# Second layer's queries, keys and values token-major in chunks of 512 columns, norm and rotation along the free dimension, output units of two groups interleaved

### What is the reference?

```python
CHUNK, SWA_Q_HEADS, SWA_KV_HEADS, SWA_HEAD_DIM = 64, 32, 4, 64

def rms_norm(x, g):
    xf = x.astype(jnp.float32)
    y = xf * lax.rsqrt(jnp.mean(xf * xf, axis=-1, keepdims=True) + EPS)
    return (y * g.astype(jnp.float32)).astype(x.dtype)

def swa_mixer(h, w_in, q_g, k_g, sinks, w_out):          # h: (1, 256, 2048), w_in: (2048, 2560)
    b, s, _ = h.shape
    pos = jnp.arange(s)
    proj = h @ w_in
    q, k, v = jnp.split(proj, [SWA_Q, SWA_Q + SWA_KV], axis=-1)
    q = rope(rms_norm(q.reshape(b, s, SWA_Q_HEADS, SWA_HEAD_DIM), q_g), pos)
    k = rope(rms_norm(k.reshape(b, s, SWA_KV_HEADS, SWA_HEAD_DIM), k_g), pos)
    v = v.reshape(b, s, SWA_KV_HEADS, SWA_HEAD_DIM)
    o = sliding_window_sink_attention(q, k, v, sinks)    # softmax over 2 chunks of 64 keys and a sink
    return o.reshape(b, s, SWA_Q) @ w_out

# rope: x1, x2 = the halves of each head; (x1*cos - x2*sin, x2*cos + x1*sin)
```

### What was edited?

Keys and values become one chunk of 512 columns, and the queries four; a chunk is eight units, the activations are the stationary side and the result is token-major, as in the first layer. The mean square is a reduction along the free dimension, the norm is one scalar_tensor_tensor per 128 tokens, and the rotation uses tables with the gain and the swap of halves folded in. Then a chunk is transposed on TensorE (wqt) and copied out by ScalarE (wqe). The norm of chunk c stands at slot 8c+7, its rotation at 8c+8 and 8c+9, its transposes at 8c+10, and its four attention units start in the four slots from 8c+11. Twelve output units, six of the first and six of the second group of columns, stand in the slots behind the projection. The score banks are 4 and 5 in turn, and all PV products use bank 7.

```diff
         OUT_EARLY = 4
-        SWA_OUT_EARLY = 3
+        SWA_OUT_EARLY = 12
+        FOX_ORDER = [(g, j) for g in range(4) for j in range(8)]
+        SWA_ORDER = [(g, j) for g in (0, 1) for j in range(6)] + [(g, j) for g in (0, 1) for j in (6, 7)] + FOX_ORDER[16:]
...
-                steps += steps_of(slot, before)
-                if i < SWA_GROUPS:
-                    if slot % 4 == 3:
-                        steps.append(("evac", FOX_N + 1 + i))
-                    steps.append(("unit", U_SWA + 8 + slot, "q", i, slot % 4))
-                elif slot - 4 * SWA_GROUPS in (1, 3, 5):
-                    n = (1, 3, 5).index(slot - 4 * SWA_GROUPS)
-                    steps.append(("unit", U_SWA_OUT + n, "o", 0, n))
-                steps += steps_of(slot, after)
+            steps = []
+            for slot in range(8 * SWA_CHUNKS + SWA_OUT_EARLY):
+                first, later = [], []
+                for c in range(1, SWA_CHUNKS):
+                    for i in range(4):
+                        u, at = 4 * (c - 1) + i, slot - (8 * c + 11 + i)
+                        first += {1: [("ex2", u)], 2: [("pn2", u)], 4: [("oh2", u)]}.get(at, [])
+                        later += {0: [("S2", u)], 2: [("PT2", u)], 3: [("PV2", u)]}.get(at, [])
+                steps += [s for kind in ("oh2", "pn2", "ex2") for s in first if s[0] == kind]
+                if slot < 8 * SWA_CHUNKS:
+                    steps.append(("unit", U_SWA + slot, "W", slot // 8, slot % 8))
+                else:
+                    n = slot - 8 * SWA_CHUNKS
+                    steps.append(("unit", U_SWA_OUT + n, "o") + SWA_ORDER[n])
+                steps += {0: [("xt", 2, 3), ("prep", 2, 3)], 1: [("rot", 0)], 2: [("sum", 2)], 4: [("rcol", 2)]}.get(slot, [])
+                c, at = divmod(slot - 7, 8)
+                if 0 <= c < SWA_CHUNKS:
+                    steps += {0: [("wsq", c), ("wrd", c), ("wln", c), ("wqn", c)], 1: [("wr1", c)], 2: [("wr2", c)],
+                              3: [("wqt", c), ("wqe", c)]}.get(at, [])
+                if slot == 8:
+                    steps.append(("wv", 0))
+                steps += [s for kind in ("PV2", "PT2", "S2") for s in later if s[0] == kind]
             return steps
 
-        def group_steps(u, kind, n, g, j, last):
-
-            steps = []
-            if j == last:
-                steps.append(("res", n, g, u))
-            steps.append(("unit", u, kind, g, j))
-            if n <= 3 and j == last:
-                steps.append(("ss", n, g))
-            if n <= 3 and j == 0 and g:
-                steps += [("xt", n, g - 1), ("prep", n, g - 1)]
+        def border_steps(units, n, last):
+
+            steps, waiting = [], None
+            for u, kind, g, j in units:
+                if j == last:
+                    steps.append(("res", n, g, u))
+                steps.append(("unit", u, kind, g, j))
+                if n <= 3 and waiting is not None:
+                    steps += [("xt", n, waiting), ("prep", n, waiting)]
+                    waiting = None
+                if n <= 3 and j == last:
+                    steps.append(("ss", n, g))
+                    waiting = g
             return steps
 
         def out_plan(base, first, n):
-            return [s for i in range(first, OUT_UNITS) for s in group_steps(base + i, "o", n, i // 8, i % 8, 7)]
+            order = FOX_ORDER if n == 1 else SWA_ORDER
+            return border_steps([(base + i, "o") + order[i] for i in range(first, OUT_UNITS)], n, 7)
...
         def unit_bank(u):
 
-            return 2 + u % 4
+            return 4 + u % 2
...
         def group_bank(kind, g):
 
             if kind in "QKV":
                 return 2 * ((3 * g + "QKV".index(kind)) % 2)
+            if kind == "s":
+                return (2, 0, 2, 6)[g]
             return 6 if kind == "o" and g == 3 else 2 * (g % 2)
 
+        def swa_tile(c):
+
+            return 4 if c == 0 else 8
...
-            for n in range(4 * SWA_GROUPS):
-                u = U_SWA + 8 + n
-                load(u, rows(swa_in, 4 * (n % 4), 4, 256 * (n // 4), 256), u % RAW)
-            for n in range(OUT_UNITS):
-                load(U_SWA_OUT + n, rows(swa_w_out[0], 2 * (n % 8), 2, 512 * (n // 8), 512), (U_SWA_OUT + n) % RAW)
+            sp.dma_start(swa_tab[:, :, :, :].rearrange("p a t d -> p (a t d)"), consts[:, col["cos"][0]:col["sin"][1]]).then_inc(s_land, 16)
+            for n in range(8 * SWA_CHUNKS):
+                c0 = 512 * (n // 8 - 1) if n >= 8 else D
+                load(U_SWA + n, rows(swa_in, 2 * (n % 8), 2, c0, 512), (U_SWA + n) % RAW)
+            for n, (g, j) in enumerate(SWA_ORDER):
+                load(U_SWA_OUT + n, rows(swa_w_out[0], 2 * j, 2, 512 * g, 512), (U_SWA_OUT + n) % RAW)
             ffn_loads(1)
 
...
-                elif kind == "evac":
-                    b = norm_bank(n)
-                    act.wait_ge(unit_done, norm_last(n) + 1)
-                    if n > 0:
-                        act.wait_ge(v_qn, n)
-                    act.activation(qs[:, :, :], ps[:, b:b + 2, 0:T], ACT.Copy).then_inc(a_half, 1)
-                elif kind == "sqs":
-                    act.wait_ge(v_qs, n + 1)
-                    act.activation(sq[:, :, :], qs[:, :, :], ACT.Square).then_inc(a_sq, 1)
...
+                elif kind == "wsq":
+                    b, w = group_bank("W", n), SWA_D * swa_tile(n)
+                    act.wait_ge(unit_done, U_SWA + 8 * n + 8)
+                    act.wait_ge(a_rc, 2)
+                    act.wait_ge(a_ss, 12)
+                    if n:
+                        act.wait_ge(w_rd, n)
+                    for t in range(TT):
+                        last = act.activation(sqj[:, t, 0:w], ps[:, b + t, 0:w], ACT.Square, scale=rcol[:, t:t + 1])
+                    last.then_inc(w_sq, 1)
+                elif kind == "wln":
+                    h = TT * swa_tile(n)
+                    act.wait_ge(w_rd, n + 1)
+                    act.activation(lnw[:, 0:h], ssw[:, 0:h], ACT.Ln, bias=eps[:, 0:1], scale=1.0 / SWA_D).then_inc(w_ln, 1)
+                    act.wait_ge(w_ln, n + 1)
+                    if n:
+                        act.wait_ge(w_qn, n)
+                    act.activation(rw[:, :, 0:swa_tile(n)], lnw[:, 0:h].rearrange("p (t h) -> p t h", t=TT), ACT.Exp,
+                                   scale=-0.5).then_inc(w_rk, 1)
+                elif kind == "wqe":
+                    act.wait_ge(w_qt, n + 1)
+                    if n == 0:
+                        act.wait_ge(g_zero, 2)
                         kzp = kz[:, :, :, :].rearrange("p (f h) a t -> p f h a t", h=2)
                         for half in range(2):
-                            src = qn[SWA_D * half:SWA_D * half + SWA_D, 0, :, :]
+                            src = ps[SWA_D * half:SWA_D * half + SWA_D, 0, :].rearrange("p (f t) -> p f t", f=2)
                             act.activation(kzp[0:SWA_D, :, half, 0, :], src, ACT.Copy)
                             last = act.activation(kzp[SWA_D:P, :, half, 1, :], src, ACT.Copy)
                         last.then_inc(a_kz, 1)
-                    act.wait_ge(p_ssq, n + 1)
-                    act.activation(lnb[:, :, :], ps[:, 7, :].rearrange("p (f t) -> p f t", f=2), ACT.Ln,
-                                   bias=eps[:, 0:1]).then_inc(a_ln, 1)
-                    act.wait_ge(a_ln, n + 1)
-                    act.activation(rb[:, :, :], lnb[:, :, :], ACT.Exp, scale=-0.5).then_inc(a_rk, 1)
-                elif kind == "evac_v":
-                    act.wait_ge(unit_done, v_last(n) + 1)
-                    b = proj_banks(v_last(n))
+                    else:
+                        for g in (2 * n - 2, 2 * n - 1):
+                            if g >= 2:
+                                act.wait_ge(s_s, 2 * g - 2)
+                            act.activation(q_chunks(g).rearrange("p c f t -> p f c t"),
+                                           ps[:, group_bank("W", n) + g % 2, :].rearrange("p (f c t) -> p f c t", f=2, t=CHUNK),
+                                           ACT.Copy).then_inc(w_qe, 1)
+                elif kind == "wv":
+                    act.wait_ge(unit_done, U_SWA + 8)
                     act.wait_ge(a_rc, 2)
+                    act.wait_ge(g_zero, 2)
+                    act.wait_ge(w_qn, 1)
                     for t in range(TT):
                         act.activation(vb[:, 2 * t, :, SWA_D:2 * SWA_D],
-                                       ps[:, b, T * t:T * (t + 1)].rearrange("p (h d) -> p h d", d=SWA_D),
+                                       ps[:, t, T:2 * T].rearrange("p (h d) -> p h d", d=SWA_D),
                                        ACT.Copy, scale=rcol[:, t:t + 1]).then_inc(a_vw, 1)
                     act.wait_ge(a_vw, 2)
...
                     tt(bt[:, g4, 0, :], bt[:, g4, 1, :], causal, ALU.add)
                     tt(bt[:, g4, 2, :], bt[:, g4, 2, :], causal, ALU.add).then_inc(v_bm, 1)
-                elif kind == "evac":
```

(160 more changed lines are left out.)

156 lines of the change are left out of this document (27 added, 129 removed).

### What does the profiler show before the change?

How to read it: one execution, slowest core, us unless ns; L and a number is a source line. 1 busy time by engine, 2 the same in 40 slices (tenths; PEclk the granted TensorE clock), 3 DMA queues, 4 the chain that set the end, 5 groups by cost and what they waited for, 6 DMA issues and landing times.

```text
span 2162.1 us, 30206 instructions
## 1 busy us (share of the span) xinstructions
PE 2132.1 (99%) x11040; PEld 1818.2 (84%) x11040; DVE 1306.2 (60%) x1573; ACT 1021.8 (47%) x1339; POOL 3.9 (0%) x9
## 2 busy tenths in 40 slices
PE   7999999999999999999999998999999999999999
PEld 6888888888888888888888886888888888888887
DVE  5655565567676676644445674556666766664443
ACT  5544554544444444443445664454444444443332
POOL 0000000000000000000000000000000000000000
PEclk9999999999999999999999998999999999999999
DMA  7655555665656666566665432566666666666665
GB/s 226 210 169 171 165 171 172 184 190 180 194 176 201 184 186 192 174 207 192 188 197 179 137 118 60 188 174 197 189 185 190 179 194 183 194 190 193 194 193 165
DMA packets 216522, 390.90 MB, mean 181 GB/s; under 512 B 12876, under 2 KB 38140, under 8 KB 216444
## 3 DMA queue, kind: packets, MB, share of 16 engines
q1 hardware_dynamic: 213712, 387.45, 59.1%
q10 hardware_dynamic: 2732, 2.39, 0.3%
HBM read 387.68 MB, written 2.11 MB: 180 GB/s over the span
## 4 chain that ended last, share of the span: by engine, by line
PE 95%; DVE 2%; ACT 1%; DMA 1%; issue 1%; ACTq 0%; DVEq 0%
PE ps L1113 40%; PE ps L1103 33%; PE ps L1109 17%; DMA bt<-c_rows 1%; PE ps L1200 1%; PE ps L1344 1%; ACT whi L575 0%; DVE wlo L834 0%; PE ps L1353 0%; DVE qtok L922 0%; ACT sqj L659 0%; PE ps L1294 0%; DVE ssh L913 0%; PE ps L1322 0%; PE ps L1361 0%
## 5 line engine op out<-in xcount | busy, mean ns | idle before, releaser
L1103 PE MATMUL ps<-hs,whi 128*128 128x512 f32 x3120 | 785.9, 394 | 0.0
L834 DVE TENSOR_TENSOR wlo<-raw,whi 128x1024 fp32r<-128x1024 f32 x376 | 459.5, 1225 | 474.3 <-ACT whi L575 474.1
L1103 PEld LDWEIGHTS ps<-hs,whi 128*128 128x128 f32 x3120 | 562.2, 189 | 102.7 <-issue 1.4
L575 ACT ACTIVATE whi<-raw 128x1024 fp32r<-128x1024 f32 x378 | 399.4, 1059 | 512.1 <-PE ps L1113 477.5
L840 DVE TENSOR_TENSOR wlo<-raw,whi 128x1024 fp32r<-128x1024 f32 x352 | 425.5, 1223 | 282.4 <-ACT whi L582 282.2
L582 ACT ACTIVATE whi<-raw 128x1024 fp32r<-128x1024 f32 x352 | 371.4, 1061 | 468.6 <-PE ps L1109 468.5
L1109 PEld LDWEIGHTS ps<-hs,wlo 128*128 128x128 f32 x3104 | 423.4, 190 | 30.5
L1109 PE MATMUL ps<-hs,wlo 128*128 128x256 f32 x3104 | 432.7, 282 | 0.0
L1113 PE MATMUL ps<-whi,gs 128*128 128x512 f32 x1408 | 348.5, 389 | 0.0
L1113 PEld LDWEIGHTS ps<-whi,gs 128*128 128x128 f32 x1408 | 263.9, 188 | 54.6
L1113 PE MATMUL ps<-whi,hs 128*128 128x512 f32 x768 | 196.7, 398 | 2.1 <-ACT whi L575 2.0
(11 more groups left out here) (147 smaller groups left out, 954.9 us busy)
## 6 DMA issues: line engine op xcount, KB each, us to landing
raw<-in_ffn_w_up SPq DMA_DIRECT2D x352, 512.0 KB, 3.7
raw<-in_ffn_w_down SPq DMA_DIRECT2D x176, 512.0 KB, 4.8
raw<-in_fox_w_in SPq DMA_DIRECT2D x98, 512.0 KB, 3.9
raw<-in_swa_w_in SPq DMA_DIRECT2D x40, 512.0 KB, 3.5
raw<-in_fox_w_out SPq DMA_DIRECT2D x32, 512.0 KB, 3.8
raw<-in_swa_w_out SPq DMA_DIRECT2D x32, 512.0 KB, 3.7
xk<-in_x SPq DMA_DIRECT2D x8, 256.0 KB, 6.6
bt<-c_rows ACTq DMA_DIRECT2D x1, 2048.0 KB, 15.0
```

What stands on the lines that cost most here:

```text
L575: act.activation(whi[slot][:, :], raw[slot][:, :], ACT.Copy).then_inc(hi_ready, 1)
L834: tt(wlo[slot][:, :], raw[slot][:, :], whi[slot][:, :].bitcast(F32), ALU.subtract).then_inc(lo_ready, 1)
L1103: return pe.matmul(ps[:, bank, :], whi[slot][:, c:c + P], moving.rearrange("p h t -> p (h t)"), start=first, stop=last)
```

### How long did it take before?

| | |
|---|---|
| median of three executions | 2163.59 us (2162.26 to 2165.42) |
| the profiled execution's own time | 2163.89 us |
| its span | 2162.1 us |
| TensorE matmuls busy | 2132.1 us, 99% |
| VectorE busy | 1306.2 us, 60% |
| ScalarE busy | 1021.8 us, 47% |
| chain that ended last | PE 95%, DVE 2%, ACT 1%, DMA 1%, issue 1% |
| TensorE busy and granted clock, 1240 to 1260 us | 20.00 us, 1.00 |
| 1310 to 1320 us | 7.25 us, 0.84 |
| 1330 to 1340 us | 5.70 us, 0.79 |
| 1340 to 1350 us | 9.31 us, 0.70 |
| a projection unit, start to start (1185.92 to 1188.71 us) | 2.79 us |
| an output unit, start to start (1347.13 to 1349.85 us) | 2.72 us |

### What was predicted before the run?

TensorE was taken to bound the kernel from about 1160 to 1350 us, up to the attention tail, where it waits for VectorE and ScalarE. Saved 36 us less 14 given back made 22 us less: 2140 us predicted, range 2127 to 2152.

### Did it help?

New time over old: 0.9953, so close to no change.

The changed kernel takes 2154.72 us (median of six executions, 2153.42 to 2155.02) against 2163.86 us before (six executions, 2162.26 to 2165.64): ratio 0.9953, interval 0.9943 to 0.9963. It is 9 us faster, where 24 us, with a range of 12 to 37, had been forecast. The profiled execution took 2153.66 us, its span is 2151.9 us.

What follows compares the result with a forecast made beforehand.

Steps and rivals of the forecast that it cites:

- TensorE's work: Second layer's attention part: 18.5 us of matmuls out, 6 us of transposes in; with unit pace and clock, 20 us less.
- the balance of the waits: TensorE's waits in the second layer's attention part: 13 us gone, 11 us new at chunk transposes, 2 us gained.
- the pace of the units: Projection units of the new form start every 2.72 us instead of 2.79, 3 us less over 40 units.
- the clock: Slowed work behind the tail's waits, some 8 us, goes; 3 us of lost clock comes back behind new stalls.
- The tail: Attention tail: twelve output units of two groups between dependent steps instead of three; nearly all 13 us of waits vanish.
- These should nearly vanish: Waits before scores, PV, probability transposes and swap, 3.1, 2.7, 6.6 and 0.7 us, nearly all in the tail, nearly go.
- The strongest way to a slower result: VectorE's burst stalls TensorE over 7 us per chunk, clock halved, dense attention units add waits: about 2172 us; slower 0.04.
- The burst of norm and rotation: On VectorE per chunk, a 12 us chain before its transposes: stalls of 4, 1 and three times 2 us, 11 us.

### Why was the prediction right in its sign and wrong in its size?

The main cause of the outcome: the work taken from TensorE came back in part as waits in the steady phase, behind chains of ScalarE and VectorE steps. TensorE's busy time in the second layer's attention part fell by 19.1 us (264.9 to 245.8), while its waits there grew by 5.6 us (13.1 to 18.7), and the stage began 3.3 us later in the profiled execution. 19.1 less 5.6 less 3.3 is the 10.2 us by which the span fell; the medians fell by 9.1 us, from 2163.86 to 2154.72. The forecast was 2140 us, range 2127 to 2152, and the measured time lies outside it. Its terms add up to 22 us, which from 2163.6 us is 2141.6 and not 2140. Of these 22 us, 20 were to be TensorE's work and 2 the balance of the waits (13 gone, 11 new). The work gave 0.9 us less, the waits were 7.6 us worse, and the later start took 3.3 us: 11.8 us in all, which leaves the 10.2 measured.

- **TensorE's work: right.** The sum was 18.5 us of constant matmuls less 6 us of transposes, 3 us from the pace of the units, and 8 us less 3 us from the clock, 20 us in all. Measured: 19.1 us. The 18.5 us is the busy time of records that overlap their neighbours; from start to start each of the eighteen matmuls held TensorE 0.86 us, 15.5 us in all, and the 36 transposes, at 0.79 us for eight, 3.6 us. The difference of 12 us is as forecast. A unit starts every 2.72 us, as said. Slowed operations, counted against the same ones at full pace, cost some 7.7 us before and 3.2 after (estimates from the starts in the two timelines).
- **The tail: right in the main.** Output units of two column groups between the last attention steps were to take away its waits and its slow clock. From 1303 us on the waits fell from 10.6 to 3.8 us. With the old tail put back into the changed kernel it took 2167.83 us, 13 to 14 us more than the changed kernel and no less than before (ratio 1.0017, interval 1.0007 to 1.0026): TensorE's busy time was 16.5 us under that of the kernel before, and its waits 17.3 us above. So without the new tail the new form of the projection gives nothing. What the new tail would give the old projection was not run.
- **"These should nearly vanish", of the 13 us of waits before scores, PV products and probability transposes: the step that failed.** They came to 14.2 us, 7.0 before the probability transposes and 7.2 before the PV products, and moved for the most part from the tail into the steady phase. The prediction read them as a fault of the tail (10.6 of the 13.1 us did stand there). But the steady phase had almost no such waits before because TensorE had just enough to do: the chain from the end of a unit through ScalarE and VectorE to the first probability transposes takes 9.2 us in both kernels; TensorE had work for all of it before, and 1.76 us too little after. The 1.75 us of work taken from TensorE there became a wait of 1.76. The change also put four attention units in four slots in a row, with one bank for the PV products, and set the next chunk's norm in the middle. That norm was priced only where its own chunk's transposes wait for it; but it also stands in the queues of VectorE and ScalarE ahead of the output split that the next PV product needs. All 7.2 us before PV products stand in the three chunks that meet a norm, and none in the fourth. The strongest way to a slower result did name that dense run as a source of waits, and gave it no time in the sum.
- **That it is the dense run with the norm in it, and neither one misplaced step nor the amount of work:** the division a slot earlier took the 7.0 us before the transposes away, and the PV products then waited 13.7 us (2153.52 us). The output split ahead of the norm cut the PV waits to 1.0 us, and the transposes waited 15.6 (2155.98 us). With both it was 2157.56 us. With the division early and the four units in every second slot, the same work took 2146.25 us, 8.5 us less than the changed kernel, and no PV product waited for an output split. A first theory, that each chunk's work on VectorE and ScalarE sets the period whatever the order, falls with that; VectorE is busy for only 24.6 of the 36.8 us that eight units take. How much of the 7.2 us a second bank for the PV products would have saved was not run.
- **The burst of norm and rotation: right in mechanism, but hidden.** Chunk transposes were to wait 1, 4 and three times 2 us. After the change they waited 1.18 and 3.37 us, and the other three not at all, as TensorE had been held up already. With the units spread all five waited, 1.17, 3.37, 1.80, 1.78 and 1.81, 9.9 us against the 11 forecast. With 1.8 us in each eight units this chain is most of why they then still take 35.4 us while TensorE is busy for 32.45.
- **The first layer, which was not in the sum.** The stage starts 3.3 us later there. Of this 1.7 us is a longer wait behind a 2048 KB broadcast, which lands in 16.7 us, not 15.0, and the rest a unit at half pace. Loading the second layer's gains later brought the landing to 14.7 us and yet only 2154.19 us. With early loads it was 16.2 to 16.7 us in five kernels and 15.2 in a sixth, so the gains' loads are likely but not shown to be the cause; why the unit ran at half pace stays open.

### What carries over to other kernels?

Before you book work taken from the bounding engine as a gain, add up what that engine has left to do between a step and the one that waits for the other engines' answer, and compare it with the length of that chain: here 9.2 us of chain stood behind 9.2 us of work, and the 1.75 us cut from that work became a wait of 1.76 us. A burst on another engine delays not only what needs its result, but each step behind it in that engine's queue. When a wait is taken away by moving one step, look for the next one that it hid: four orders of the same dense schedule gave 18 to 21 us of waits each, and of the schedules tried only the less dense one gave time back. Work with no open dependencies, like output units of a second column group, belongs where the chains are longest.

### What did the runs show of the hardware?

- A wait of some 2 us of TensorE is followed by slowed work in some cases and not in others. In the changed kernel three waits of 2.07 to 2.10 us stand at the same place in three chunks: behind two, at 1239 and 1276 us, the PV products run at full pace (0.46 us for the first two records), and behind the third, at 1312.73 us, they take 0.77 us. The granted clock of 1310 to 1320 us is 0.83 there. The wait of 3.37 us that the changed kernel and its six variants share was followed by a slowed unit in six of the seven (2.80 to 3.76 us for its eight high-part matmuls) and by one at full pace (2.09 us) in the seventh. So the clock's share of such a schedule is uncertain in a forecast by some microseconds: the stage's busy time was 245.8 us in the changed kernel and 248.8 in the one that only loads two small tables later, with waits of 18.7 and 17.7 us.
- The float32 mean-square matmul of 128x512 held TensorE for 0.86 us (1224.56 to 1225.42 us) where one of the same size takes 0.23 us in a unit, whose weights are fp32r; a group of four or eight float32 transposes of 128x128 costs 0.41 or 0.79 us. So eighteen constant matmuls held TensorE 15.5 us, and the 36 transposes that came in their place 3.6.
